# Prompt attention scores from a prepared Wq K^T, and prompt pooling from a prepared product of projection and group matrix

**Profile.** The page is one execution under the profiler, slowest core; times in us unless marked ns, Lnnn a source line. Parts: engine busy times, 40 slices in busy tenths (PEclk is TensorE's granted clock), DMA queues, the critical chain, the costliest instruction groups (busy, mean ns, idle before and its releaser), DMA issues.

```text
span 1975.2 us, 35596 instructions; the slowest of 8 cores (1962.2 to 1975.2 us)
## 1 busy us (share of the span) xinstructions
PE 1917.2 (97%) x12040; PEld 949.8 (48%) x12040; DVE 1012.2 (51%) x1877; ACT 608.2 (31%) x1278; POOL 384.4 (19%) x900
## 2 busy tenths in 40 slices
PE   6999999999999999999999999999999999989997
PEld 2555544444454444444444555444545455544445
DVE  4556564333656564333566667433355565643335
ACT  3454232112551132112563223211145322321113
POOL 2112222111111222111112233111111223311100
PEclk9999999999999999999999999999999999999998
DMA  8877967654545558658689788844454678864422
GB/s 183 125 107 101 153 89 104 78 76 63 66 58 78 67 67 106 76 75 151 112 181 178 130 138 140 116 76 75 75 87 82 117 124 140 139 108 73 73 46 91
DMA packets 112462, 203.67 MB, mean 103 GB/s; under 512 B 17184, under 2 KB 28192, under 8 KB 112160
## 3 DMA queue, kind: packets, MB, share of 16 engines
q0 software_dynamic: 85248, 169.91, 58.6%
q1 hardware_dynamic: 27040, 31.49, 6.4%
HBM read 357.45 MB, written 15.21 MB: 189 GB/s over the span
## 4 chain that ended last, share of the span: by engine, by line
PE 89%; DMA 3%; DVE 3%; ACT 2%; issue 2%; DVEq 0%; SPq 0%; ACTq 0%
PE bank L721 58%; PE bank L712 28%; DMA aC<-x_p 2%; DMA scr<-st_p 1%; PE bank L732 1%; DVE hT L1061 1%; PE bank L820 1%; PE bank L863 1%; DMA xT<-x_p 1%; ACT scr L1008 0%; DVE xT L1061 0%; DVE aP L1168 0%; DVE scr L1146 0%; ACT aA L931 0%; DVE scr L1135 0%
## 5 line engine op out<-in xcount | busy, mean ns | idle before, releaser
L721 PE MATMUL bank<-hT,wring 128*128 128x512 bf16 (+1 forms) x7008 | 1316.9, 343 | 5.9 <-DVE aA L1202 2.6
L721 PEld LDWEIGHTS bank<-hT,wring 128*128 128x128 bf16 x7008 | 590.2, 98 | 652.3 <-issue 15.6
L1245 POOL DMA_DIRECT2D wring<-w_in x352 | 187.8, 543 | 787.9 <-PE bank L712 524.6
L1020 ACT ACTIVATE scr<-bank 128x512 f32<-128x512 f32 (+1 forms) x240 | 125.2, 522 | 549.8 <-PE bank L721 549.8
L1213 DVE TENSOR_TENSOR scr<-bank,scr 128x512 f32<-128x512 f32 x160 | 95.6, 598 | 278.3 <-PE bank L712 275.9
L712 PE MATMUL bank<-mgR,wring 128*128 128x512 bf16 (+2 forms) x832 | 132.8, 318 | 2.1 <-DVE xT L1226 2.1
L712 PE MATMUL bank<-aP,wring 128*128 128x512 bf16 (+1 forms) x640 | 127.3, 342 | 2.4 <-DVE aP L1168 2.4
L712 PE MATMUL bank<-aC,wring 128*128 128x512 bf16 (+1 forms) x640 | 127.7, 343 | 1.7 <-DVE aP L1168 1.7
L712 PE MATMUL bank<-aA,wring 128*128 128x512 bf16 (+1 forms) x640 | 127.3, 342 | 0.0
L1211 DVE TENSOR_TENSOR scr<-bank,scr 128x512 f32<-128x512 f32 (+1 forms) x80 | 47.8, 597 | 153.6 <-PE bank L712 145.8
L1095 DVE TENSOR_TENSOR scr<-bank,scr 128x512 f32<-128x512 f32 (+1 forms) x80 | 47.7, 597 | 111.0 <-PE bank L721 101.4
(11 more groups left out here) (131 smaller groups left out, 1606.7 us busy)
## 6 DMA issues: line engine op xcount, KB each, us to landing
wring<-w_in POOLq DMA_DIRECT2D x352, 256.0 KB, 7.2
mgR<-ck POOLq DMA_DIRECT2D x32, 512.0 KB, 9.5
mgR<-cv POOLq DMA_DIRECT2D x32, 512.0 KB, 8.6
wring<-w_kv POOLq DMA_DIRECT2D x32, 256.0 KB, 13.0
wring<-w_bc POOLq DMA_DIRECT2D x32, 256.0 KB, 6.0
wring<-w_bp POOLq DMA_DIRECT2D x32, 256.0 KB, 6.7
wring<-w_ba POOLq DMA_DIRECT2D x32, 256.0 KB, 6.0
wring<-w_o POOLq DMA_DIRECT2D x32, 256.0 KB, 4.4
```

The costliest lines, as they stand in the source:

```text
L721: ins_ = pe.matmul(out, wgt(block_no, kc), hT[:, kc, t.col:t.col + t.n], start=(kc == 0), stop=(kc == KC - 1))
L1020: a.activation(out=sg[:, 0:n], in_=bk(st, 0)[:, 0:n], func=AF.Sigmoid).then_inc(mine, 1)
L1245: g.dma_start(out=wring[:, issued % RING, 0:src.shape[1]], in_=src).then_inc(dsem["W%d" % (issued % RING)], 16)
```

**Starting point.**

| | before |
|---|---|
| time, median of 3 runs | 1967.84 us (1967.26 to 1971.45) |
| profiled execution, span of the slowest core | 1975.2 us (cores 1962.2 to 1975.2) |
| TensorE (PE) busy | 1917.2 us, 97%, 12040 matmuls |
| VectorE (DVE) busy | 1012.2 us, 51% |
| ScalarE (ACT) busy | 608.2 us, 31% |
| GpSimd (POOL) busy | 384.4 us, 19% |
| DMA moved | 203.67 MB, mean 103 GB/s |
| weight queue (q0) | 169.91 MB, 58.6% of 16 engines' span |
| chain that ended last | PE 89%, DMA 3%, DVE 3%, ACT 2%, issue 2% |
| mean granted TensorE clock, median core of each die | 0.993, 0.994 |

**Computes.**

```python
def layer(x, mem_k, mem_v, conv_prev, pool_prev, pos, norm_g, w_in, ..., pool_w, pool_scale, ...):
    h = rmsnorm(x, norm_g)
    hc, bc, cc, gc, hp, gp, q, ga, mc, mp, ma = jnp.split(h @ w_in, idx, axis=-1)
    ...                                            # short convolution branch
    p_ext = jnp.concatenate([pool_prev, hp], axis=1)          # 15 earlier positions
    mixed = causal_multiscale_pool(p_ext, pos)                # mean over 2, 4, 8, 16 positions, minus hp
    pooled = jnp.einsum('btgc,gcd->btgd', mixed, pool_w)      # a 256x256 matrix per group
    pool_br = (pooled * pool_scale * jax.nn.silu(gp)) @ w_br_pool
    s = jnp.einsum('bthd,bmhd->bhtm', qh, mem_k) * (256 ** -0.5)   # 256 memory rows
    p = jax.nn.softmax(s, axis=-1)
    o = jnp.einsum('bhtm,bmhd->bthd', p, mem_v).reshape(b, t, 1024)
    att_br = (o * jax.nn.silu(ga)) @ w_br_att
    merged = sigmoid(mc) * conv_br + sigmoid(mp) * pool_br + sigmoid(ma) * att_br
    return x + merged @ w_out, u_ext[:, -2:], p_ext[:, -15:]
```

**Patch.** Prompt attention: attA and attB become attS (scores straight from h against a prepared 1024x256 matrix of the head, in two halves of a tile) and attG (the gate). The matrix is made on the chip (foldA), from the head's K and a transposed Wq (a new input), once a layer; it goes through DRAM and comes back as two bf16 blocks of the ring, except in the first block, where it is read in place. Prompt pooling: the group's projection and its 256x256 matrix are multiplied on the chip (foldP), once a layer, and stored likewise; poolA then projects with the product, and the mean of that is scaled and gated at once, with no poolB for prompt tiles. The sample tile keeps both old ways and loads their weights beside the new ones; its projection takes the 15 prompt columns ahead of it too, for the output of the last rows. The lag between scores and transposes falls from two tiles to one, K and V of the memory are made at other places, and the pool state of the sample has two pairs of buffers.

```diff
+    def fold_att(l, J):
+        w = [blk(ins["wqT"][l, 2 * J + dc]) for dc in range(2)]
+        key = "fw" if l else "fa%d" % (J % 2)
+        st = P.add("foldA", banks=4, pe=4, act=4, l=l, J=J, w=w, key=key, staged=staged)
+        free(w, st)
+        P.add("fst", which="A", l=l, J=J, key=key, of=st, done=P.dma_done(key))
+    def fold_pool(l, g):
+        w = [blk(ins["wpT"][l, 2 * g + jj]) for jj in range(2)] + [blk(ins["pool_w"][l, g])]
+        st = P.add("foldP", banks=4, pe=4, act=4, l=l, g=g, w=w, key="fw", staged=staged)
+        P.add("fst", which="P", l=l, J=g, key="fw", of=st, done=P.dma_done("fw"))
+    def folded(which, l, J):
+        ids = [blk(ins["f_q" if which == "A" else "f_p"][l, J, q]) for q in range(2)]
...
@@ attention, the plan
-                w_of[hh] = [blk(win(off, 2 * hh + q)) for off in (OFF_Q, OFF_GA) for q in range(2)]
+                if bno == 0 and hh < 3:
+                    kv_head(0, hh + 1)
+                first = [None, None] if bno == 0 else folded("A", l, hh)
+                w_of[hh] = first + [blk(win(OFF_GA, 2 * hh + q)) for q in range(2)]
+                if sample:
+                    w_of[hh] += [blk(win(OFF_Q, 2 * hh + q)) for q in range(2)]
...
-                if k >= 1:
-                    att_B()
-                c = att_T(k - 2) if k >= 2 else None
-                st = P.add("attA", banks=4, pe=4, act=4, dve=2, ...)
-                if c:
-                    att_C(k - 2, c)
+                b0 = att_S(k, 0, t, hh, w)
+                if k >= 1:
+                    att_T(k - 1)
+                b1 = att_S(k, 1, t, hh, w)
+                st = att_G(k, t, hh, w)
+                if k >= 1:
+                    att_C(k - 1)
+                if bno == 0 and t is P0 and hh < 3:
+                    fold_att(0, hh + 1)
+                if bno == 1 and k >= 4:
+                    fold_pool(1, k - 4)
...
@@ convolution, pooling, merging, the plan
-            if bno == 0 and j >= 4:
-                kv_head(1, j - 4)
+            if bno == 0 and j < 7:
+                fold_pool(0, j - 3)
...
-                w = [blk(win(off, 2 * g + q)) for off in (OFF_HP, OFF_GP) for q in range(2)] + [blk(ins["pool_w"][l, g])]
+                w = folded("P", l, g) + [blk(win(OFF_GP, 2 * g + q)) for q in range(2)]
+                if sample:
+                    w += [blk(win(OFF_HP, 2 * g + q)) for q in range(2)] + [blk(ins["pool_w"][l, g])]
...
+                if bno == 0:
+                    kv_head(1, g)
...
+                if bno == 0 and bi == 2 and 1 <= j <= 4:
+                    fold_att(1, j - 1)
...
@@ TensorE
+                elif k == "foldA":
+                        for kc in (2 * q, 2 * q + 1):
+                            i = mm(b[:, (kc % 2) * 256:(kc % 2 + 1) * 256], [(wgt(f["w"][dc], kc), KTp[:, 2 * f["J"] + dc, :]) for dc in range(2)])
+                elif k == "foldP":
+                        for kc in (2 * q, 2 * q + 1):
+                            i = mm(b[:, (kc % 2) * 256:(kc % 2 + 1) * 256],
+                                   [(wgt(f["w"][jj], kc), wring[:, f["w"][2] % RING, jj * 256:(jj + 1) * 256]) for jj in range(2)])
...
-                elif k == "attB":
-                    for tc in range(4):
-                        i = mm(b[:, (tc % 2) * 256:(tc % 2 + 1) * 256],
-                               [(qb[:, dc * 512 + tc * 128:dc * 512 + (tc + 1) * 128], KTp[:, f["l"], 2 * f["hh"] + dc, :]) for dc in range(2)])
+                elif k == "attS":
+                    for tc in (2 * q, 2 * q + 1):
+                        for kc in range(KC):
+                            i = pe.matmul(b[:, (tc % 2) * 256:(tc % 2 + 1) * 256], hT[:, kc, t.col + tc * 128:t.col + (tc + 1) * 128], rhs,
+                                          start=(kc == 0), stop=(kc == KC - 1))
...
@@ the weight queue (GpSimd)
+                    if issued in made:
+                        key, value = made[issued]
+                        w.wait_ge(dsem[key], value)
                     g.dma_start(out=wring[:, issued % RING, 0:src.shape[1]], in_=src).then_inc(dsem["W%d" % (issued % RING)], 16)
```

More of the change, by code:

```diff
@@ L126, in make_plan @@
     P = Plan()
-    blocks, freed = [], []
+    blocks, freed, made = [], [], {}
     def blk(ap2d):
@@ L189, in nsq, with nsum @@
         sq_parts[t.col] = (sq_parts[t.col] if lo else []) + [st]
-    def nsum(t, sq, inside=False):
-        st = P.add("nsum", banks=1, pe=1, act=2, t=t, sq=sq, parts=sq_parts[t.col], inside=inside)
+    def nsum(t, sq):
+        st = P.add("nsum", banks=1, pe=1, act=2, t=t, sq=sq, parts=sq_parts[t.col])
         sum_of[t.col] = st
@@ L289, in make_plan @@
         P.next_bank %= P.ring_of_banks
[L292 to L300, removed]
+        if bno == 0:
+            items = [(t, hh) for hh in range(4) for t in (P0, P1)]
+        else:
+            items = [(P0, 0), (P0, 1), (P1, 0)] + [(S0, 0)] * sample + [(P1, 1)] + [(S0, 1)] * sample
+            items += [(t, hh) for hh in (2, 3) for t in [P0, P1] + [S0] * sample]
@@ L301, in att_B, with att_S, att_G @@
+        atts = []
+        def att_S(k, q, t, hh, w):
+            b = P.add("attS", banks=1, pe=1, act=2, dve=4, k=k, q=q, l=l, hh=hh, t=t, w=w, staged=bno == 0)
+            P.take(b, "e", E_SLOTS[q])
+            P.let_go(E_SLOTS[q], ("attS", "dve", b.end("dve")))
+            if q == 0:
+                P.take(b, "p", P_SLOTS[k % 2])
+            return b
+        def att_G(k, t, hh, w):
+            g = P.add("attG", banks=2, pe=2, act=2, dve=2, k=k, l=l, hh=hh, t=t, w=w)
             for q in range(2):
-                P.take(b, "e%d" % q, E_SLOTS[q])
@@ L303, in att_B @@
-                P.let_go(E_SLOTS[q], ("attB", "dve", b.at["dve"] + 5 + 2 * q))
-            P.take(b, "p", P_SLOTS[k % 2])
-            aB_.append(b)
+                P.take(g, "g%d" % q, G_SLOTS[2 * (k % 3) + q])
+            return g
         def att_T(k):
-            b = aB_[k]
-            c = P.add("attT", banks=2, pe=2, act=2, a=aA_[k], b=b)
-            P.let_go(b.buf["p"], ("attT", "pe", c.end("pe")))
+            b0, b1, _ = atts[k]
+            c = P.add("attT", banks=2, pe=2, act=2, b=b1, b0=b0)
@@ L311, in att_T, with att_C @@
+            P.let_go(b0.buf["p"], ("attT", "pe", c.end("pe")))
             P.take(c, "pT", T_SLOTS[k % 2])
[L312 to L316, removed]
+            atts[k].append(c)
+        def att_C(k):
+            _, _, g, c = atts[k]
+            d = P.add("attC", banks=2, pe=2, dve=2, g=g, c=c, l=l, hh=g.f["hh"], t=g.f["t"])
             P.let_go(c.buf["pT"], ("attC", "pe", d.end("pe")))
@@ L353, in make_plan @@
             if t is tiles[-1]:
-                free(w_of[hh], st)
+                free([i for i in w if i is not None], st)
         assert not late
[L356 to L366, removed]
+        K = len(atts)
+        after = [lambda: att_T(K - 1), lambda: att_C(K - 1)]
         def pool_state(g):
-            st = P.add("stp", l=l, g=g, done=P.dma_done("pst", 2))
+            st = P.add("stp", l=l, g=g, done=P.dma_done("pst%d" % (g % 2), 2))
             for q in range(2):
-                P.take(st, "e%d" % q, POOL_SE[q])
+                P.take(st, "e%d" % q, POOL_SE[g % 2][q])
+            states[g] = st
+        states = {}
         conv_no[0] = 0
@@ L397, in pool_B @@
         def pool_B(a):
[L398 to L410, removed]
+            g = a.f["g"]
+            b = P.add("poolB", banks=2, pe=2, dve=2, l=l, g=g, t=S0, w=a.f["w"][6], a=a)
+            for q in range(2):
+                P.let_go(a.buf["e%d" % q], ("poolA", "pool", a.end("pool")), ("poolB", "pe", b.end("pe")), ("poolB", "dve", b.end("dve")))
+            free(a.f["w"], b)
+            if g < 2:
+                pool_state(g + 2)
@@ L419, in make_plan @@
             if t.kind == "S":
[L420 to L425, removed]
+                a = P.add("poolA", banks=4, pe=4, act=6, dve=2 * (sums + 1), pool=2, l=l, g=g, t=t, w=w, at0=False)
+                a.f["state"] = states[g]
+                for q in range(2):
+                    a.buf["e%d" % q] = POOL_SE[g % 2][q]
+                    P.take(a, "s%d" % q, POOL_S[q])
+                    P.let_go(POOL_S[q], ("poolA", "dve", a.end("dve")))
@@ L426, in make_plan @@
+                behind.append(a)
+            else:
+                p = no % 2
+                a = P.add("poolA", banks=4, pe=4, act=4, dve=2 * (sums + 2 + (2 if at0 else 0)), pool=4, l=l, g=g, t=t, w=w, at0=at0)
+                for q in range(2):
                     P.take(a, "e%d" % q, POOL_E[p][q])
@@ L428, in make_plan @@
                     P.take(a, "g%d" % q, POOL_G[p][q])
[L429 to L432, removed]
+                    P.let_go(POOL_G[p][q], ("poolA", "dve", a.end("dve")))
+                    P.take(a, "s%d" % q, POOL_S[q])
+                    P.let_go(POOL_S[q], ("poolA", "dve", a.end("dve")))
                 no += 1
[L434 to L437, removed]
+            if t is P1:
+                if sample and g < 3:
```

(94 more changed lines are left out.)

275 lines of the change are left out of this document (161 added, 114 removed).

**Forecast.** The prediction took the kernel to be bound by TensorE, 97% busy where the change acts. From 1967.8 us it took 28 us of saved TensorE work and added 7 us of weight-traffic waits: about 1946 us, range 1932 to 1962 us.

**After the run.** The kernel now needs 0.95% less time.

| | before | after |
|---|---|---|
| time | 1969.11 us (median of 4) | 1947.85 and 1952.05 us |
| ratio of times, 95% interval | 1 | 0.9905 (0.9886 to 0.9923) |
| profiled execution, span of the slowest core | 1975.2 us | 1950.5 us |
| spans of the eight cores | 1962.2 to 1975.2 us | 1931.7 to 1950.5 us |
| PE busy, matmuls | 1917.2 us, 12040 | 1890.5 us, 12424 |

The change makes the kernel faster by 0.95%, 18.7 us on the scale of 1969.1 (15 to 22 by the interval). The median of all four executions after, 1978.82 us, means nothing here, since two of them ran with one die at a lower clock.

What follows compares the result with a forecast made beforehand.

Steps and rivals of the forecast that it cites:

- The main cause: TensorE, 97% busy, loses 256 score matmuls against K and 128 group-matrix matmuls in attention and pooling, together 66.1 us.
- Equal columns cost equal time, plus 4 us: Prompt attention: 512 projection matmuls of 512 columns (115.5 us) become 1024 score matmuls of 256 (119.6 us), +4 us.
- Preparation at 33.3 us: Preparing Wq K^T and Wp Wg: twice 128 matmuls of 256 columns, 0.130 us each, adds 33.3 us to TensorE.
- TensorE saves 28 us: TensorE's net saving: 66.1 removed, less 4 for moved scores, 33.3 for preparation and 0.8 for the sample tile, about 28 us.
- The waits inside attention and pooling as a few microseconds: TensorE waits ending inside attention and pooling were read as a few microseconds in all, so matmuls were counted first.
- Some 5 us of waiting at the start: First 50 us, DMA 0.88 busy: second head's K and V blocks and transposed Wq wanted before first scores, some 5 us.
- Some 2 us for the DMA near 1000 us: From 1000 to 1100 us, DMA at 0.90: sample tile makes each head read six blocks for four, some 2 us more.
- The wait on the sample's pool mean, for which nothing was counted: Sample tile's 9.3 us wait on its pool mean may shrink by a few with double state buffers; counted as nothing.
- The strongest way to be slower: Prepared-block reads hold up the in-order weight queue, 32 places at 1.3 us, 42 us, giving 1982 us; chance of slower 0.08.

**Why the prediction was right, and which of its terms were off.**

Forecast was 1946 us, in a range of 1932 to 1962, and faster with a chance of 0.87. Measured was a ratio of 0.9905, which is 1950 us on the scale of the 1969.1 us of before. The direction, the size and the main cause held. Of the terms on waiting, the one for the stretch near 1000 us was too small and the one for the start too large; a gain for which nothing was counted came, and so did a wait that was not foreseen. These errors are larger than the error of the sum, so that it came within 4 us is in part luck.

**The main cause.** The kernel is faster because TensorE, which is busy 97% of the span, has about 27 us less to do at a like clock (an estimate, from the ledger below), against 28 forecast; its busy time fell by 34.2 us on core 3, whose clock rose, and by 22.4 us on core 1, whose clock fell. Matmuls against K and by the group matrix, 66.1 us, went away; preparing the two products once a layer costs 30.6 us and is used in two blocks each. Two runs show that such work is paid for on the path. With 128 matmuls of 512 columns put back into pooling as spare work, the kernel took 0.9981 (0.9949 to 1.0014) of before, so most of the gain was gone; on core 3, which does not wait for the caches, TensorE's busy time rose by 27.2 us and the span by 23.5. With half of the preparation left out, 13.7 us less of it, the kernel was 11.4 us faster.

**Equal columns cost equal time, plus 4 us.** The forecast was that 16 projections of 512 columns become 32 score matmuls of 256 for 4 us in all. The scores take 121.6 us, 0.119 us each, where 119.6 had been forecast. On core 3 the long projections lost 118.2 us (1263.5 to 1145.3) where 115.5 was forecast, so the exchange cost 3.4 us there. On core 1, with a clock of 0.990 and the waits for the caches, they lost 111.0 (1263.0 to 1152.0); the 7 us between the two cores go with the clock and not with the exchange.

**Preparation at 33.3 us.** It took 30.6 us.

**TensorE saves 28 us.** By the groups that changed it is 30.8 us on core 3 and 23.9 on core 1, by all busy time 34.2 and 22.4. The ledger below takes the clock out of these and comes to 26 and 28 us.

**The waits inside attention and pooling as a few microseconds.** That reading of the rows was too low: on core 4, the slowest before, those for pooling's means and gated output were 13.4 us and those of attention some 8.

**Some 5 us of waiting at the start.** TensorE's busy time between 50 and 100 us fell from 49.0 to 45.9 us on core 1, and in the first 50 us it rose by 1.3, so about 2 us were given back. What ended the named waits there was the memory's normalisation, 2.3 us for 1.0, and a multiply of the convolution on VectorE, for which the matmuls of V waited 1.8 us, not a weight block.

**Some 2 us for the DMA near 1000 us.** This is the step that was too small. The place and the cause were right. One core of each neighbouring two (1, 2, 5 and 6 in the profiled execution) waited 6.9 to 10.1 us for the sample's caches, the clock of core 1 was 0.95 in the stretch of 1200 to 1300 us where core 3 had 1.00 and both had 0.98 before, and the metric is the slowest core. With the 32 added weight reads of the sample's blocks left out and the same matmuls, the waits fell to 0 to 3.8 us, all cores came together, and the kernel took 0.9812 of the time before, 18 us less than the change. That run leaves out weights that the sample needs, so its 37 us are a bound and not a kernel to be had; half of them are lost to these reads. It takes both sides: with the reads in place but the spare matmuls put back, these waits were at most 0.9 us. Between 1000 and 1300 us the caches' V took 8.8 us in the median to land on core 1 before the change, 20.0 after it, and 13.6 without the added reads. Whether their bytes or their places in the one queue did it was not separated.

**The wait on the sample's pool mean, for which nothing was counted.** It did go, with the matmuls' own wait for the gated output, 7.6 to 13.4 us per core. With a single pair of state buffers and the last group's matmul in its old place it came back as 12.4 to 16.3 us, and the time rose by 6 us, with intervals that just overlap. So about a third of the measured gain is from the rescheduling and not from fewer matmuls, as far as such intervals can tell.

**Not foreseen: 11.2 us of waiting for the transposed probabilities on ScalarE.** I first laid it on the shorter lag between scores and transposes; with the old lag of two tiles the wait was 10.4 us and the time the same (0.9918). The timeline shows held-over multiplies of 2.72 us ahead of the maximum on VectorE, which hold up the exponentials and the copies behind them. That is read from the trace and not tested.

**A ledger for two cores.** The waits are the sum of all rows of TensorE's matmuls in each core's waits view. Busy time holds what the clock takes, so the clock is no term of its own; 1 minus the mean granted clock, times the span, is an estimate of its part.

| | core 3 | core 1 |
|---|---|---|
| span before, after | 1970.2, 1931.7 us | 1963.4, 1950.5 us |
| TensorE's busy time | 1914.8 to 1880.6, -34 us | 1912.9 to 1890.5, -22 us |
| all waits of TensorE | 44.9 to 41.6, -3 us | 41.2 to 50.2, +9 us |
| sum, measured | -37.5, -38.5 us | -13.4, -12.9 us |
| clock's part of busy time, estimate | -8 us | +6 us |
| busy time without it, estimate | -26 us | -28 us |

Every core has the same work taken away; the waits and the clock decide how much of that gain the slowest one keeps.

**The strongest way to be slower,** that reads of prepared blocks hold up the in-order weight queue in each of 32 places, did not come: among the waits of TensorE that the profile after names, none ends on a weight block, on any core.

**By halves.** With attention changed alone the kernel took 0.9967 (0.9956 to 0.9978) of before, so attention gives 6.5 us and pooling with its buffers, on top of it, the other 12.

The Trainium skill, page "HBM Reference", section "Specifications (TRN2)", says that the two cores of a pair share the bandwidth of their memory. The traces agree in form: in the profiled executions of the change, of the variant with the old lag and of the one with half the preparation, the cores that ended later were 1, 2, 5, 6, then 0, 2, 4, 6, then 1, 3, 5, 7, always one of each neighbouring two. With the 32 reads left out the neighbours' spans lay within 3.0 to 4.8 us of each other, for 12.8 to 13.9 with them. That the neighbours are such pairs, and that their shared memory is why one of them falls behind, no run here isolates.

**What to carry to other kernels.**

Where TensorE is 97% busy, a product that can be formed once and used in several passes is worth its matmul count, priced by busy time over count of the same shape. Then look at what the faster engine now overtakes: loads that fitted before with nothing to spare turn into waits, on some cores first, and the slowest core is the metric. A change that adds reads should be priced in the stretch where DMA is already at 0.9. Rows of before and after are compared on the same core, with its clock beside them: here the slowest cores alone made an exchange of 3 us look like one of 10. And a wait that a trace names should be tested before a cause is named for it.

**What was not expected of the hardware.**

Weight loads of 128x128 ahead of every 256-column matmul hardly slowed the stream: scores took 0.119 us each, near the 0.117 us of before's 256-column matmuls in chains of eight, and 128-column matmuls of the memory's V 0.062 us (15.8 us for 256). The Trainium skill, page "TensorE: Matmul & The Clock Gate", section "Wait — 56ns, not 53.3ns?", gives the columns over 2.4 GHz plus about 2.5 ns from start to start, 215.7 ns for 512 columns. The spare matmuls come close: 128 of them raised core 3's busy time by 27.2 us, 212 ns each. The mean over all long projections of the change is higher, 225 ns on core 3 (1145.3 us for 5088).

The split within neighbouring cores was not expected either. Which of the two falls behind changes between executions, and the gap is 12.8 to 13.9 us in the profiled execution of the change. Something of the kind was there before, when neighbours lay 5.7 to 10.2 us apart. Part of it stood in the waits for the pool and its mean: 12.1 and 7.6 us on cores 0 and 1, 13.4 and 9.6 on cores 4 and 5.
